# Transposed attention probabilities in the four widest query tiles: the second piece of each head is copied out of PSUM by VectorE, the first still by ScalarE

## The chip, the cores and the metric

The kernel runs on one core of a Trainium2 chip. The metric is the device time of one execution in microseconds, as the median of repeated executions. Times inside an execution come from one profiled execution, counted from its start.

## What is computed

One step of a streaming encoder layer, for a prompt of 1024 tokens and a sample of 64 tokens with 512 cached ones. The layer normalises the input, projects it to 2464 columns, runs three groups of heads side by side (the token mixer), projects their outputs back, and then runs a gated MLP with a short convolution. The change lies in the two groups of attention heads:

```python
def mla_fn(qa, qp):                       # 8 heads of softmax attention, block-causal
    s = (einsum("bqhd,bkhd->bhqk", qn, k_nope) + einsum("bqhd,bkd->bhqk", qr, kr_all)) * mla_scale
    w = softmax(where(mask, s, -1e30))
    return einsum("bhqk,bkhd->bqhd", w, v_mla)

def sb_fn(qa, qp):                        # 4 heads of stick-breaking attention, strictly causal
    zz = einsum("bqhd,bkhd->bhqk", qs, sk_all) * sb_scale
    log_beta = log_sigmoid(zz)
    log_1mb = where(mask, log_beta - zz, 0.0)
    after = cumsum(log_1mb, reverse=True) - log_1mb
    w = where(mask, exp(log_beta + after), 0.0)
    return einsum("bhqk,bkhd->bqhd", w, sv_all)
```

The third group, four heads of retention, shares the engines with them but not the changed code.

## The kernel before

Everything is in float32; large products are split into high and low parts. The stages follow one another: norm and input projection (to about 340 us), the token mixer (about 340 to 797 us), output projection, MLP, final norm. The change touches the mixer alone.

**Units.** The mixer goes through nine tiles of queries in the order `SEQ`: tile 0 is the sample, tiles 1 to 8 are the prompt's blocks of 128. A tile has twelve units, one per attention head, in the order `KINDS`: S M M S M M and so on, S for a stick-breaking head and M for a softmax head. Tile n (from 1 up) has n blocks of 128 keys, so tiles 5, 6, 7 and 8 have 640, 768, 896 and 1024 keys.

**Pieces.** The weights of a unit must be transposed before they multiply the values. TensorE does this block by block into a PSUM bank, up to four blocks at a time; such a group is a piece. Units of tiles 1 to 4 have one piece. Units of tile 0 and of tiles 5 to 8 have two: the first has four blocks, the second has one block in tiles 0 and 5, then 2, 3 and 4 blocks in tiles 6, 7 and 8. A piece is copied from PSUM into one of four slots of `pT` (L1176), and from there multiplied with the values (`weigh`, L2121).

**Steps.** All engines run the same loop over steps, written out by hand, and each works in program order. In step t, TensorE does `scores` of unit t (L2072 or L2076); `weigh` of the unit whose pieces were transposed in step t-1; `transposes` of one unit's pieces (L2101; an M unit two steps after its scores, an S unit five steps after); and one part of the front of the next tile (`front`: its projections and transposes, until tile 8 is prepared). Every third step (t mod 3 = 2) transposes an S unit; it is called an S step here. Every twelfth step (t mod 12 = 5) is also an S step, and after the S unit's two pieces it transposes the finished mix of the tile before as two more pieces, X0 and X1 (L2092, copied at L1169). This is called a mix step.

**Two PSUM banks for pieces.** Pieces alternate between banks 4 and 5, so the transposes of piece q wait until piece q-2 has been copied (`pieces_done`, L570). In a mix step X0 waits for the copy of the S unit's first piece, and X1 for that of its second.

**ScalarE in a step:** `softmax_exp` (L1136) or `stick_log` (L1148 to L1150) of unit t-1, `stick_weights` (L1156) of unit t-4, then `copy_piece` for all pieces of the step, then its share of the front.

**VectorE in a step:** `row_max` of unit t (L1600 to L1604) or `stick_logits` (L1616, L1617), both of which wait for the scores; `head_output` of the unit weighed in this step (L1639 to L1645); in S steps `stick_sums` of unit t-2 (L1626, and the scan L1629, which `order` prints as a SCALAR_TENSOR_TENSOR); then retention's output, in steps 103 to 105 the split of a weight tile (L1650), and the share of the front. GpSimd does one operation per S unit (L893) after the scan.

The lines in TensorE's loop that tie these together:

```python
def transposes(x):
    q = PIECE_NO[x]
    if q >= 2:
        pieces_done(pe, ORDER[q - 2])
...
def weigh(i):
...
    for k, (_, size, tile_) in enumerate(blocks):
        x = (kind, i, k // 4)
        if k % 4 == 0:
            pieces_done(pe, x)
```

Of the kernel before, what the change touches and what calls it, by code (L numbers as in the profile page):

```python
# [145 lines left out]
UNITS = [(n, kind, h) for n in range(NTILE) for kind, h in KINDS]  # L146
# [39 lines left out]
def key_blocks(n):  # L186

    if n == 0:
        return [(512 + P * j, P, 4 + j) for j in range(4)] + [(LP, LS, 8)]
    return [(P * j, P, j) for j in range(SEQ[n] + 1)]  # L190
# [28 lines left out]
PIECES = plan_pieces()  # L219
STEPS = len(PIECES)  # L220
ORDER = [x for step in range(STEPS) for x in PIECES[step]]
PIECE_NO = {x: q for q, x in enumerate(ORDER)}
W_NO = {x: w for w, x in enumerate(x for x in ORDER if x[0] != "X")}
N_PIECES = len(W_NO)
PV_ORDER = [x[1] for x in ORDER if x[0] != "X" and x[2] == 0]
# [54 lines left out]
def build(nc, I, O, stop_after=None):  # L280
# [4 lines left out]
    with ctx:  # L285
        def sem(name):
            return ctx.enter_context(nc.semaphore(name))
# [6 lines left out]
        bank = [psum[:, i, :] for i in range(8)]  # L294
# [100 lines left out]
        pT = s3("pT", [4, 4, P])  # L395
# [127 lines left out]
        s_wa = sem("stick_exponents_written")  # L523
        s_w = sem("stick_weights_written")
        s_tr = sem("piece_transposed")
        s_pt = sem("piece_copied")
        s_pv = sem("piece_weighed")
        s_o = sem("head_output_written")
        s_mst = sem("mixT_stored")
# [39 lines left out]

        def pieces_done(eng, x):  # L570

            eng.wait_ge(s_pt, PIECE_NO[x] + 1)

        class Chain:

# [339 lines left out]
        def _(act):  # L915
# [210 lines left out]
            def softmax_exp(i):  # L1126
# [3 lines left out]
                if j >= 3:  # L1130
                    before = max(x for x in range(i) if UNITS[x][1] == "M" and count_units("M", x) == j - 3)
                    nb = len(key_blocks(UNITS[before][0]))
                    act.wait_ge(s_tr, PIECE_NO["M", before, (nb + 3) // 4 - 1] + 1)
                if j >= 4:
# [4 lines left out]
            def stick_log(i):  # L1139
# [4 lines left out]
                if j >= 2:  # L1144
                    before = [x for x in range(i) if UNITS[x][1] == "S"][-2]
                    nb = len(key_blocks(UNITS[before][0]))
                    act.wait_ge(s_tr, PIECE_NO["S", before, (nb + 3) // 4 - 1] + 1)
                ch.link(act.activation(e, zsb[:r, j % 2, :w], ACT.Abs))  # L1148
# [9 lines left out]
            def copy_piece(x):  # L1158
                kind, i, j = x
                q = PIECE_NO[x]  # L1160
                act.wait_ge(s_tr, q + 1)
                src = bank[4 + q % 2].rearrange("p (k n) -> p k n", k=4)
                if kind == "X":
                    if i and j == 0:
                        act.wait_ge(s_mst, 16 * min(i, NTILE - 1))
                    r = rows_of(i)

                    out = mixT[:, 4 * j:4 * j + 4, :r] if i < NTILE - 1 else mix_raw[:, 4 * j:4 * j + 4, LP - P:LP]
                    act.activation(out, src[:, :, :r], ACT.Copy).then_inc(s_pt, 1)  # L1169
                    return  # L1170
                n, wn = UNITS[i][0], W_NO[x]
                r = rows_of(n)
                blocks = key_blocks(n)[4 * j:4 * j + 4]
                if wn >= 4:
                    act.wait_ge(s_pv, wn - 3)
                last = act.activation(pT[:, wn % 4, :len(blocks), :r], src[:, :len(blocks), :r], ACT.Copy)\  # L1176
                    if blocks[-1][1] == P else None
                if last is None:
                    if len(blocks) > 1:
                        act.activation(pT[:, wn % 4, :len(blocks) - 1, :r], src[:, :len(blocks) - 1, :r], ACT.Copy)  # L1180
                    last = act.activation(pT[:LS, wn % 4, len(blocks) - 1, :r], src[:LS, len(blocks) - 1, :r], ACT.Copy)
                last.then_inc(s_pt, 1)
# [21 lines left out]
            for step in range(-12, STEPS):  # L1204
                m, s = divmod(step + 12, 12)
                for lag, kind, do in ((1, "M", softmax_exp), (1, "S", stick_log), (4, "S", stick_weights)):
                    if 0 <= step - lag < len(UNITS) and UNITS[step - lag][1] == kind:
                        do(step - lag)
                for x in PIECES.get(step, []):
                    copy_piece(x)  # L1210
                if m == 0:
                    cache_copy(s)
                if m < NTILE:
                    front(m, s)
                if step - EARLY_SPLIT in range(3):
                    split_hi(0, step - EARLY_SPLIT, step - EARLY_SPLIT, first=True)
                if s == 0 and 0 < m <= NTILE:
                    group_rstd(m - 1)
# [88 lines left out]
            for t in range(NTILE):  # L1307
                r, i = ROWS[t], t % FIN_SLOTS
# [10 lines left out]
        def _(dve):  # L1319
# [300 lines left out]
            def stick_sums(i):  # L1620

                n = UNITS[i][0]
                r, w, j = rows_of(n), n_keys(n), count_units("S", i)
                e = esb[:r, j % 2, :w]
                dve.wait_ge(s_l, j + 1)
                ch.link(dve.scalar_tensor_tensor(out=e, in0=zsb[:r, j % 2, :w], scalar=0.0, in1=e, op0=ALU.max,  # L1626
                                                 op1=ALU.add))
                back = e[:, ::-1]
                dve.tensor_tensor_scan(back, back, zero[:r, :].broadcast_to([r, w]), 0.0, ALU.add, ALU.add).then_inc(s_c, 1)  # L1629

            def head_output(i):
# [4 lines left out]
                if kind == "M":  # L1636
                    j = count_units("M", i)
                    dve.wait_ge(s_p, j + 1)
                    ch.link(dve.reciprocal(rowsum[:r, j % 4, 1:2], rowsum[:r, j % 4, 0:1]))  # L1639
                    dve.wait_ge(s_pv, W_NO[kind, i, (nb + 3) // 4 - 1] + 1)  # L1640
                    dve.tensor_scalar(mixtok[:r, n % 2, 64 * h:64 * h + 64], o, rowsum[:r, j % 4, 1:2], None,
                                      ALU.mult).then_inc(s_o, 1)
                else:
                    dve.wait_ge(s_pv, W_NO[kind, i, (nb + 3) // 4 - 1] + 1)
                    dve.tensor_copy(mixtok[:r, n % 2, 768 + 64 * h:832 + 64 * h], o).then_inc(s_o, 1)  # L1645

            def split_lo(n3, raw, slot):

                dve.wait_ge(s_wh, 3 * n3 + raw + 1)
                dve.tensor_tensor(wt_lo[:, slot], wt_raw[:, raw], wt_hi[:, slot].bitcast(F32), ALU.subtract)\  # L1650
                    .then_inc(s_wlow, 1)
# [11 lines left out]
            for step in range(-12, STEPS):  # L1663
                m, s = divmod(step + 12, 12)
                if 0 <= step < len(UNITS):
                    (row_max if UNITS[step][1] == "M" else stick_logits)(step)
                for x in PIECES.get(step - 1, []):
                    if x[0] != "X" and x[2] == 0:
                        head_output(x[1])
                if 0 <= step - 2 < len(UNITS) and UNITS[step - 2][1] == "S":  # L1670
                    stick_sums(step - 2)
                if s == 0 and 0 < m <= NTILE:
                    retention_out(m - 1)
                if step - EARLY_SPLIT in range(3):
                    split_lo(0, step - EARLY_SPLIT, step - EARLY_SPLIT)
                if m == 0:
                    cache_copy(s)
                    late_vectors(s)
                if m < NTILE:
                    front(m, s)  # L1680
# [133 lines left out]
        def _(pe):  # L1814
# [265 lines left out]
            def transposes(x):  # L2080
                kind, i, j = x
                q = PIECE_NO[x]
                if q >= 2:
# [186 lines left out]
```

## Time and profile before

| | us |
|---|---|
| median of the runs shown (1717.59 to 1725.1) | 1717.87 |
| the profiled execution's own time | 1719.77 |
| its span in the profile | 1718.1 |

| engine | busy us over the span | share |
|---|---|---|
| TensorE, matmuls | 1643.7 | 96% |
| TensorE, weight loads (beside matmuls) | 1483.6 | 86% |
| VectorE | 1067.6 | 62% |
| ScalarE | 608.7 | 35% |
| GpSimd | 170.5 | 10% |

TensorE is the busiest engine over the whole span, and also in the stage of the change. Of the chain of work that ended last, 87% is TensorE, 5% ScalarE and 4% VectorE. The lists below are read so: PE is TensorE's matmuls, PEld its weight loads, DVE is VectorE, ACT is ScalarE; `[1.07 <-ACT pT L1176]` behind an instruction says that the engine stood idle for 1.07 us before it, until ACT had done line 1176. In a windows view the busy times of PE, PEld, DVE, ACT and POOL stand in this order, each with its count of instructions, and then the granted clock, the DMA engines' share and GB/s. The granted clock of TensorE is 1.00 at 2.4 GHz and 0.50 at 1.2 GHz.

### The profile page before, as it was taken

To read this page: it belongs to the slowest core of one execution; us is meant where nothing else is said; L and a number is where in the kernel's file an instruction comes from. 1 tells how busy PE (TensorE), PEld (TensorE's weight loads), DVE (VectorE), ACT (ScalarE), POOL (GpSimd) and SP (SyncE) were. 2 spreads that over 40 slices of the span, in tenths; PEclk is the share of its full clock that TensorE was granted. 3 is DMA by queue.
4 is the path that set the end of the run, shared out by engine and by line. 5 is a ranking of instruction groups with operands and counts; after the bars stand their busy time and mean duration, and the time that the engine had idled before them with its cause. 6 is when DMAs were issued, how large, how long until landed. Compare 5 with 4: busy or idle time off the path is not lost.

```text
span 1718.1 us, 27404 instructions
## 1 busy us (share of the span) xinstructions
PE 1643.7 (96%) x9986; PEld 1483.6 (86%) x9986; DVE 1067.6 (62%) x2325; ACT 608.7 (35%) x1199; POOL 170.5 (10%) x226
## 2 busy tenths in 40 slices
PE   6899999989999999998998999999999999999996
PEld 3599999646766777778998999999999999999996
DVE  3776655447676767666236665666666666665657
ACT  4621000236566667576135222222222222222213
POOL 0011111313222221111200000000000000000000
PEclk9899999979898999999999999999999999999999
DMA  9555555511111110035101111111111111111003
GB/s 332 195 155 160 173 161 167 178 37 42 61 48 48 49 48 5 13 124 197 50 26 48 39 50 37 37 61 37 49 37 39 59 37 49 37 47 51 12 1 117
DMA packets 114221, 133.61 MB, mean 78 GB/s; under 512 B 14954, under 2 KB 91545, under 8 KB 112793
## 3 DMA queue, kind: packets, MB, share of 16 engines
q1 hardware_dynamic: 110809, 121.76, 22.2%
q0 software_dynamic: 3328, 10.73, 1.8%
q8 instruction: 53, 0.87, 0.2%
q14 instruction: 31, 0.25, 0.0%
HBM read 107.47 MB, written 27.23 MB: 78 GB/s over the span
## 4 chain that ended last, share of the span: by engine, by line
PE 87%; ACT 5%; DVE 4%; issue 3%; DMA 0%; SPq 0%; ACTq 0%; DVEq 0%
PE psum L2152 34%; PE psum L2216 15%; PE psum L1918 11%; PE psum L2121 6%; PE psum L2072 3%; PE psum L2101 3%; PE psum L2076 2%; PE psum L2004 2%; PE psum L1946 1%; PE psum L1951 1%; PE psum L1822 1%; PE psum L1984 1%; DVE h_lo L1440 1%; ACT pT L1176 1%; PE psum L1844 1%
## 5 line engine op out<-in xcount | busy, mean ns | idle before, releaser
L2152 PE MATMUL psum<-act_hi,wt_parts 128*128 128x362 f32 (+1 forms) x2496 | 614.6, 328 | 9.4 <-DVE act_lo L1440 5.2
L1758 DVE SCALAR_TENSOR_TENSOR residual<-psum,mod,residual 128x364 f32<-128x364 f32 (+2 forms) x704 | 299.5, 493 | 257.6 <-PE psum L2216 257.6
L2152 PEld LDWEIGHTS psum<-act_hi,wt_parts 128*128 128x128 f32 x2496 | 441.1, 189 | 12.1 <-issue 6.8
L2152 PE MATMUL psum<-act_lo,wt_parts 128*128 128x362 f32 (+1 forms) x1248 | 408.1, 327 | 0.0
L2216 PE MATMUL psum<-u_hi,wt_parts 128*128 128x362 f32 (+1 forms) x1056 | 263.1, 330 | 3.0 <-issue 3.0
L2152 PEld LDWEIGHTS psum<-act_lo,wt_parts 128*128 128x128 f32 x1248 | 235.2, 188 | 0.0
L2216 PEld LDWEIGHTS psum<-u_hi,wt_parts 128*128 128x128 f32 x1056 | 188.0, 189 | 3.3 <-issue 3.3
L2216 PE MATMUL psum<-u_lo,wt_parts 128*128 128x364 f32 (+1 forms) x528 | 174.5, 330 | 0.0
L1918 PE MATMUL psum<-w_hi,h_hi 128*128 128x308 f32 x512 | 158.2, 309 | 2.7 <-DVE h_lo L1440 2.1
L1918 PE MATMUL psum<-w_lo,h_hi 128*128 128x308 f32 x512 | 156.7, 306 | 0.0
L1918 PE MATMUL psum<-w_hi,h_lo 128*128 128x308 f32 x512 | 156.1, 305 | 0.0
L1278 ACT ACTIVATE u_hi<-u_val 128x362 fp32r<-128x362 f32 (+1 forms) x66 | 33.4, 508 | 291.0 <-DVE u_val L1741 291.0
L1257 ACT ACTIVATE a_ext<-psum 128x364 f32<-128x364 f32 (+1 forms) x88 | 32.1, 392 | 224.9 <-PE psum L2152 224.9
L2121 PEld LDWEIGHTS psum<-v_mla,pT 128*128 128x128 f32 (+1 forms) x656 | 80.6, 190 | 32.1 <-issue 20.1
L1650 DVE TENSOR_TENSOR wt_parts<-wt_raw,wt_parts 128x1024 fp32r<-128x1024 f32 x74 | 91.0, 1232 | 21.7 <-ACT wt_parts L1197 21.7
L1176 ACT ACTIVATE pT<-psum 128x512 f32<-128x512 f32 (+3 forms) x156 | 69.3, 476 | 98.5 <-PE psum L2101 98.3
L1918 PEld LDWEIGHTS psum<-w_hi,h_hi 128*128 128x128 f32 x512 | 97.1, 190 | 4.8 <-DVE h_lo L1440 2.5
L2216 PEld LDWEIGHTS psum<-u_lo,wt_parts 128*128 128x128 f32 x528 | 100.3, 190 | 0.0
L1918 PEld LDWEIGHTS psum<-w_hi,h_lo 128*128 128x128 f32 x512 | 96.8, 189 | 0.0
L1918 PEld LDWEIGHTS psum<-w_lo,h_hi 128*128 128x128 f32 x512 | 96.8, 189 | 0.0
L2121 PE MATMUL psum<-v_mla,pT 128*128 128x64 f32 (+1 forms) x656 | 82.1, 271 | 12.9 <-ACT pT L1176 10.5
L2072 PE MATMUL psum<-kT,qT 96*128 96x512 f32 (+4 forms) x224 | 86.4, 498 | 1.2 <-DVE zsb L1617 1.2
(236 smaller groups left out, 2221.3 us busy)
## 6 DMA issues: line engine op xcount, KB each, us to landing
wt_raw<-in_w_up SPq DMA_DIRECT2D x44, 512.0 KB, 3.9
ada_raw<-in_w_ada SPq DMA_DIRECT2D x32, 512.0 KB, 3.9
wt_raw<-in_w_down SPq DMA_DIRECT2D x22, 512.0 KB, 4.4
w_raw<-in_w_in SPq DMA_DIRECT2D x16, 616.0 KB, 5.5
z_scratch<-z_out POOLq DMA_DIRECT2D x64, 154.0 KB, 3.1
z_in<-z_scratch SPq DMA_DIRECT2D x8, 1232.0 KB, 5.3
ada_first<-in_w_ada SPq DMA_DIRECT2D x16, 512.0 KB, 11.6
xT_scratch<-xT SPq DMA_DIRECT2D x1, 4352.0 KB, 18.4
```

The source lines that it names most:

```text
L1176: last = act.activation(pT[:, wn % 4, :len(blocks), :r], src[:, :len(blocks), :r], ACT.Copy)\
L1278: act.activation(u_hi[:, slot, a:b], u_val[:, c % 2, :b - a], ACT.Copy).then_inc(s_uh, 1)
L1650: dve.tensor_tensor(wt_lo[:, slot], wt_raw[:, raw], wt_hi[:, slot].bitcast(F32), ALU.subtract)\
L1758: last = dve.scalar_tensor_tensor(out=res[:, d, a:b], in0=bank[4 + q % 4][:, a - CHUNKS[c][0]:b - CHUNKS[c][0]], scalar=mod[:, 40 + d, whi ...
L1918: last = pe.matmul(out[:r, 0:ZG], hh[:, k, P * t:P * t + r], ww[:, slot, k, :], start=(k == 0 and m == 0), stop=(k == KT - 1 and m == 2))
L2004: last = pe.matmul(b7[:r, 0:384], qnT[:, k, :r], w_uq[:, k, 384 * (s - 2):384 * (s - 1)], start=(k == 0), stop=(k == 2))
L2072: last = pe.matmul(out, qT[:QD, slot, h, :r], kT[:QD, h, first + a:first + b], start=True, stop=True)
L2076: last = pe.matmul(out, sqT[lo:lo + 64, slot, h // 2, :r], skT[lo:lo + 64, h // 2, first + a:first + b], start=True, stop=True)
L2101: last = pe.transpose(out[:size, P * k:P * k + r], src[:, col - first:col - first + size], ident[:r, :r])
L2121: last = pe.matmul(bank[pv_bank(v)][:r, 64 * (v % 8):64 * (v % 8) + 64], pT[:size, W_NO[x] % 4, k % 4, :r], vals, start=(k == 0), stop=(k ...
L2152: last = pe.matmul(out[:, :b - a], ww[:, slot, P * k:P * k + P], aa[:, k, a:b], start=(k == 0 and m == 0), stop=(k == KT - 1 and m == 2))
L2216: last = pe.matmul(bank[4 + q % 4][:, :b - a], ww[:, ring, P * d:P * d + P], uu[:, slot, a:b], start=(m == 0), stop=(m == 2))
```

## The change

Second pieces of units in tiles 5 to 8 (48 in all, twelve a tile: 32 of M units and 16 of S units) are copied by VectorE with one `tensor_copy`, under a semaphore of its own. ScalarE keeps the first pieces, all pieces of tile 0, and X0 and X1. VectorE makes its copy after `head_output` and, in S steps, after `stick_sums`; retention's output, weight splits and front come behind it.

```diff
+def by_vector(x):
+
+    return x[0] != "X" and x[2] == 1 and UNITS[x[1]][0] > 0
+
+
+COPY_NO = {x: q for part in (False, True) for q, x in enumerate(x for x in ORDER if by_vector(x) == part)}
...
-        s_pt = sem("piece_copied")
+        s_pt = sem("piece_copied_by_scalar")
+        s_ptD = sem("piece_copied_by_vector")
...
-            eng.wait_ge(s_pt, PIECE_NO[x] + 1)
+            eng.wait_ge(s_ptD if by_vector(x) else s_pt, COPY_NO[x] + 1)
...
                 for x in PIECES.get(step, []):
-                    copy_piece(x)
+                    if not by_vector(x):
+                        copy_piece(x)
...
+            def copy_piece(x):
+
+                _, i, j = x
+                n, wn = UNITS[i][0], W_NO[x]
+                blocks = len(key_blocks(n)[4 * j:4 * j + 4])
+                dve.wait_ge(s_tr, PIECE_NO[x] + 1)
+                dve.wait_ge(s_pv, wn - 3)
+                dve.tensor_copy(pT[:, wn % 4, :blocks, :],
+                                bank[4 + PIECE_NO[x] % 2].rearrange("p (k n) -> p k n", k=4)[:, :blocks, :])\
+                    .then_inc(s_ptD, 1)
...
                 if 0 <= step - 2 < len(UNITS) and UNITS[step - 2][1] == "S":
                     stick_sums(step - 2)
+                for x in PIECES.get(step, []):
+                    if by_vector(x):
+                        copy_piece(x)
                 if s == 0 and 0 < m <= NTILE:
                     retention_out(m - 1)
```

No matmul, weight load, transpose or DMA is added, removed or moved on TensorE, GpSimd or the DMA queues.

VectorE in the mix step of tile 8, before; `maxes` belongs to `row_max`, `mixtok` to `head_output`, `esb` to `stick_sums`, and the last three rows to the next step:

```order
L1600 MEMSET psum 64x64 [waits scores_multiplied]
L1603 TENSOR_REDUCE maxes<-psum 128x1 [waits softmax_exp_written,vector_chain]
L1604 TENSOR_SCALAR maxes<-maxes 128x1 [waits vector_chain]
L1639 RECIPROCAL rowsum<-rowsum 128x1 [waits softmax_exp_written]
L1641 TENSOR_SCALAR mixtok<-psum,rowsum 128x64 [waits piece_weighed,vector_chain]
L1626 SCALAR_TENSOR_TENSOR esb<-zsb,esb 128x1024 [waits stick_log_written]
L1629 SCALAR_TENSOR_TENSOR esb<-esb,zero 128x1024 [waits vector_chain]
L1616 COPY zsb<-psum 128x896 [waits stick_exponents_written,scores_multiplied]
L1617 TENSOR_TENSOR zsb<-psum,causal_sb 128x128
L1645 COPY mixtok<-psum 128x64 [waits piece_weighed]
```

The same place on VectorE after (line numbers are higher by 10 to 24):

```order
L1610 MEMSET psum 64x64 [waits scores_multiplied]
L1613 TENSOR_REDUCE maxes<-psum 128x1 [waits softmax_exp_written,vector_chain]
L1614 TENSOR_SCALAR maxes<-maxes 128x1 [waits vector_chain]
L1649 RECIPROCAL rowsum<-rowsum 128x1 [waits softmax_exp_written]
L1651 TENSOR_SCALAR mixtok<-psum,rowsum 128x64 [waits piece_weighed,vector_chain]
L1636 SCALAR_TENSOR_TENSOR esb<-zsb,esb 128x1024 [waits stick_log_written]
L1639 SCALAR_TENSOR_TENSOR esb<-esb,zero 128x1024 [waits vector_chain]
L1664 COPY pT<-psum 128x512 [waits piece_weighed,piece_transposed]
L1626 COPY zsb<-psum 128x896 [waits stick_exponents_written,scores_multiplied]
L1627 TENSOR_TENSOR zsb<-psum,causal_sb 128x128
L1655 COPY mixtok<-psum 128x64 [waits piece_weighed]
```

The copy of the S unit's second piece (L1664) now stands behind the two operations of `stick_sums`, and ahead of the next step's `stick_logits`.

ScalarE around the same mix step, before; the copies of one step's two pieces are printed as one row with x2:

```order
L1176 ACTIVATE pT<-psum 128x512 [waits piece_weighed,piece_transposed] x2
L1136 ACTIVATE prob,rowsum<-psum,maxes 128x1024 [waits head_output_written,piece_transposed,maximum_ready]
L1176 ACTIVATE pT<-psum 128x512 [waits piece_weighed,piece_transposed] x2
L1169 ACTIVATE mixT<-psum 128x512 [waits mixT_stored,piece_transposed]
L1169 ACTIVATE mixT<-psum 128x512 [waits piece_transposed]
L1136 ACTIVATE prob,rowsum<-psum,maxes 128x1024 [waits head_output_written,piece_transposed,maximum_ready]
```

And after:

```order
L1185 ACTIVATE pT<-psum 128x512 [waits piece_weighed,piece_transposed]
L1145 ACTIVATE prob,rowsum<-psum,maxes 128x1024 [waits head_output_written,piece_transposed,maximum_ready]
L1185 ACTIVATE pT<-psum 128x512 [waits piece_weighed,piece_transposed]
L1178 ACTIVATE mixT<-psum 128x512 [waits mixT_stored,piece_transposed]
L1178 ACTIVATE mixT<-psum 128x512 [waits piece_transposed]
L1145 ACTIVATE prob,rowsum<-psum,maxes 128x1024 [waits head_output_written,piece_transposed,maximum_ready]
```

One copy per step is gone from ScalarE; its two copies of the mix (L1178) follow the first piece's copy at once.

## Rows read from the trace of the kernel before

**Rows 1.** Windows view, tiles 5 to 8: stretch, busy (x) by engine, clock, DMA.

```profile
570.00:795.00 225.00, 216.71 (x1376) 166.15 (x1375) 148.99 (x312) 150.74 (x286) 46.03 (x38) 1.00 0.17 53
```

**Rows 2.** Waits, 570 to 795 us: in total, times, longest.

```profile
ACT pT L1176 <- PE psum L2101: 57.7, 33, 4.2
PE psum L2121 <- ACT pT L1176: 4.8, 9, 1.1
PE psum L2092 <- ACT pT L1176: 1.7, 4, 0.6
```

**Rows 3.** Groups by shape, 560 to 795 us: busy us, mean ns, idle before.

```profile
L1176 ACT ACTIVATE pT<-psum 128x512 f32<-128x512 f32 x61 | 34.8, 591 | 57.7 <-PE psum L2101 57.7
...
L1645 DVE COPY mixtok<-psum 128x64 f32<-128x64 f32 x18 | 3.9, 215 | 4.9 <-PE psum L2121 4.9
...
L1616 DVE COPY zsb<-psum 128x512 f32<-128x512 f32 x4 | 2.7, 684 | 0.0
...
L1544 DVE COPY skT<-psum 128x256 f32<-128x256 f32 x3 | 1.2, 416 | 0.0
```

**Rows 4.** Timeline, mix step of tile 8: start, duration, engine, line, operation.

```profile
751.80 1.04 PE L2101 MATMUL psum<-ident_sb,esb 128*128 128x128 f32 x8
753.10 1.15 PE L2092 MATMUL psum<-ident_sb,mixtok 128*128 128x128 f32 x8 [0.25 <-ACT pT L1176]
...
753.53 2.29 DVE L1629 TENSOR_TENSOR_SCAN esb<-esb,zero 128x1024 f32<-128x1024 f32 x1
```

**Rows 5.** Timeline, mix step of tile 5.

```profile
582.59 1.09 PE L2092 MATMUL psum<-ident_sb,mixtok 128*128 128x128 f32 x8 [0.58 <-ACT pT L1176]
583.02 1.49 DVE L1629 TENSOR_TENSOR_SCAN esb<-esb,zero 128x640 f32<-128x640 f32 x1
```

**Rows 6.** Timeline, the last two S steps with sums (104 and 107).

```profile
769.47 2.00 PE L2121 MATMUL psum<-sv,pT 128*128 128x64 f32 x16
...
765.67 1.23 DVE L1650 TENSOR_TENSOR wt_parts<-wt_raw,wt_parts 128x1024 fp32r<-128x1024 f32 x1 [2.86 <-ACT wt_parts L1197]
...
770.01 2.29 DVE L1629 TENSOR_TENSOR_SCAN esb<-esb,zero 128x1024 f32<-128x1024 f32 x1
...
782.66 1.97 PE L2121 MATMUL psum<-sv,pT 128*128 128x64 f32 x16 [0.34 <-ACT pT L1176]
...
783.00 2.29 DVE L1629 TENSOR_TENSOR_SCAN esb<-esb,zero 128x1024 f32<-128x1024 f32 x1
```

**Rows 7.** Timeline, where TensorE or ScalarE was late before (steps 85, 97, 106).

```profile
676.34 1.52 PE L2121 MATMUL psum<-v_mla,pT 128*128 128x64 f32 x12 [0.79 <-ACT pT L1176]
...
732.47 1.06 ACT L1148 ACTIVATE esb<-zsb 128x1024 f32<-128x1024 f32 x1 [0.33 <-DVE zsb L1617]
...
779.47 1.97 PE L2121 MATMUL psum<-v_mla,pT 128*128 128x64 f32 x16 [1.07 <-ACT pT L1176]
```

**Rows 8.** Windows view, three of the mixer's six stretches at the lower clock.

```profile
363.20:380.30 17.10, 15.96 (x49) 8.04 (x50) 7.75 (x15) 8.18 (x19) 2.84 (x3) 0.50 0.27 90
...
482.70:486.10 3.40, 3.40 (x14) 2.98 (x14) 2.99 (x6) 1.41 (x5) 1.00 (x1) 0.50 0.64 223
520.20:530.40 10.20, 10.20 (x35) 7.25 (x36) 6.19 (x13) 5.26 (x14) 1.27 (x1) 0.50 0.36 134
```

**Rows 9.** Timeline, idle TensorE before one such stretch, and later without one.

```profile
520.10 1.41 PE L2121 MATMUL psum<-v_mla,pT 128*128 128x64 f32 x6 [1.76 <-DVE mixtok L1641]
...
798.09 0.57 PE L2152 MATMUL psum<-act_hi,wt_parts 128*128 128x364 f32 x2 [2.02 <-DVE act_lo L1686]
```

**Rows 10.** Groups at the lower clock (520.2 to 530.4), then the higher (530.5 to 560).

```profile
L2121 PE MATMUL psum<-v_mla,pT 128*128 128x64 f32 x11 | 2.6, 402 | 1.8 <-DVE mixtok L1641 1.8
...
L2072 PE MATMUL psum<-kT,qT 96*128 96x512 f32 x2 | 1.9, 1061 | 0.0
...
L2121 PE MATMUL psum<-v_mla,pT 128*128 128x64 f32 x44 | 5.8, 274 | 0.8 <-ACT pT L1176 0.8
L2072 PE MATMUL psum<-kT,qT 96*128 96x512 f32 x10 | 5.1, 593 | 0.0
```

## The prediction

> **What bounds the kernel now.** I read the windows of the changed stage first, then its waits, then the order of instructions in its steps. Nothing outside tiles 5 to 8 is touched, and there TensorE is busy for 216.7 of 225 us at the full clock, ScalarE and VectorE for about 150 each [rows 1]. So TensorE sets the end, and only what makes it wait, or no longer wait, moves the time. In the waits, ScalarE's copies wait for the transposes 33 times, 57.7 us in total; the other way round, TensorE waits for ScalarE's copies 4.8 us before products with the values and 1.7 us before transposes of the mix [rows 2]. That 6.5 us is all that faster copies can give back, even if every wait went away. The third thing to see is what VectorE is doing when a second piece is ready, since the copy queues there behind it.
>
> **What the change removes and adds.** ScalarE loses 48 copies, VectorE gains 48. The shapes on ScalarE take up to 591 ns (four blocks). VectorE's copies out of PSUM take 215 ns for 64 columns, 416 for 256 and 684 for 512 [rows 3]; on the line through these, 128 columns take 0.28 us and 384 take 0.55. These are the prices that I use: 0.28, 0.42, 0.55 and 0.68 us in tiles 5, 6, 7 and 8. The bounds are close (0.22 and 0.69 for all tiles), and throughput is not in question: twelve copies in each of four tiles come to 23 us of VectorE, which has 76 us free in the stage [rows 1]. What counts is when the copy can start.
>
> In **M steps** it starts in time. VectorE has finished the row maximum and the head output when the transposes end, and the product with the second piece comes a whole scores operation later. I cost these 32 copies at nothing on TensorE, since those scores hide them.
>
> In **S steps** VectorE's queue is row maximum, head output, and the two operations of the sums, and the copy stands behind the scan. In the mix step of tile 8 the transposes of the S unit start at 751.80 and are over by 752.8, but the scan runs from 753.53 to 755.82 [rows 4]. The copy then ends at 756.5. (An instruction starts about a tenth before the one ahead of it is done, and a waiting engine goes on about a tenth after; these cancel and I leave both out.) Two things on TensorE wait for it.
>
> First, **X1 in the mix steps**. The eight transposes of the mix started at 753.10 [rows 4], so the second four at about 753.6, half of the group's 1.15 us later. Now they need the bank that VectorE frees at 756.5: a stall of 2.9 us. In tile 5 the group starts at 582.59, X1 at 583.0, the scan ends at 584.51 and the copy at 584.8 [rows 5]: 1.8 us. Tiles 6 and 7, worked the same way, lie between with 2.1 and 2.5. TensorE has nothing else to do, for its queue is in order and the next scores stand behind X1. The four together: **+9.3 us**.
>
> Second, **the product with the second piece**, which starts 0.9 us after its group (half of the sixteen matmuls). In step 107 the group starts at 782.66 and the second half at 783.5; the scan ends at 785.29 and the copy at 786.0 [rows 6]: 2.4 us. In step 104 it is 770.4 against 772.30 + 0.68 = 773.0, so 2.6; but there the maximum started late because of a weight split at 765.67 that had waited for ScalarE [rows 6], and ScalarE gets to it about 0.5 us sooner without its second copy: 2.1. Step 98 gives 0.9 by the same reckoning. In the other S steps the next tile's front lies between transposes and product and hides most: four come out at 0.1 to 0.4, together 1.0, the rest below zero. Together: **+6.4 us**.
>
> One more loss: in step 97 ScalarE's logarithm waited 0.33 us for VectorE's logits [rows 7], TensorE's product then for ScalarE. The three-block copy before those logits delays that chain by its 0.55 us: **+0.5**.
>
> **What it gives back.** Where the copies were late behind ScalarE's four long operations, the first piece still comes from ScalarE, in the same place of its queue. It comes sooner only by the copy that is gone from the step before (0.27 to 0.5 us), or because TensorE itself is later. The 0.79 us in step 85 [rows 7] shrink by 0.4, a like wait in step 73 by 0.3; the 1.07 us in step 106 [rows 7] vanish, since the stall of step 104 lies ahead of them, and 0.4 of a wait in step 109 for the same reason: **-2.2 us**. The bounds of this term are 0 and -6.5.
>
> The sum of stalls is 9.3 + 6.4 + 0.5 - 2.2 = **+14.0 us**.
>
> **The clock.** In the mixer's earlier, narrower tiles the granted clock fell to 0.50 six times, for 3.4 to 17.1 us; the shortest and the two longest stand in [rows 8], the other three lasted 6.8. Each fall came within a few us of the start or end of an idle stretch of TensorE of 1.0 to 1.8 us, as the one from 520.2, just after 1.76 us of idleness [rows 8, 9]. In tiles 5 to 8 it never fell [rows 1], though TensorE once idled for 1.07 us [rows 7]; and 2.02 us before 798.09, ahead of dense work, brought no fall [rows 9]. So idleness of this length can do it, and need not. The change makes six stalls of 1.8 to 2.9 us and one of 0.9 in this stage. I take four falls of the middle length, 6.8 us. At the lower clock a matmul with the values takes 402 ns instead of 274 and scores of 512 columns 1061 instead of 593 [rows 10], 1.5 to 1.8 times as long, so about 0.38 of a low stretch is lost: 2.6 us each, **+10.4 us**. The bounds are no fall (0) and seven falls of 10.2 us (+27).
>
> Forecast: 14.0 + 10.4 = +24.4 us. The profiled execution took 1719.8 us, 1.9 above the median; it goes to 1744.2, and the median of 1717.9 to **1742**.
>
> **The rivals.**
>
> (1) The clock holds. Everything as above, without falls: +14.0, 1732. For it: none in these tiles so far, and 2.02 us once without one. Against it: six falls in the same stage after shorter idleness.
>
> (2) Sharing pays. Neither engine is full [rows 1], so two engines empty the banks at once, TensorE's waits for copies vanish, and no new one comes. The result is between -2.2 and -6.5, so 1711 to 1716. It needs the copy in S steps to be done before X1 starts, which in tile 8 means 753.6, where the scan alone ends at 755.82 [rows 4]; VectorE would have to run its sums more than two microseconds sooner, and they follow scores and a product that TensorE ends no sooner. That is the point from which it decides, and the rows are against it. The Trainium skill, "TensorEngine Tiling (Array Packing)", section "PSUM Bottleneck", advises to use both ScalarE and VectorE for emptying PSUM. By that rule alone this rival would be the outcome; the trace agrees only as far as M steps go, since both engines have free time, but not at the same moments.
>
> (3) The copy is placed but not felt: the stalls are there, yet half of them fall on time that TensorE loses anyway in the same steps, and no clock falls. +7, 1725. Against it: TensorE's idle time in the stage is 8.3 of 225 us [rows 1], and little of it follows a mix step directly.
>
> (4) Worse: a late VectorE also delays row maxima and logits, ScalarE's chain follows, and the clock falls at each stall. +14 and +27, some 1759. Against it: VectorE waits for scores in most M steps and so catches up.
>
> That the change does not do what it says can be left out: the instructions stand in the new order on both engines.
>
> **How the numbers follow.** Forecast (two to six falls) 0.55, 1735 to 1753; the clock holds 0.25; sharing pays 0.06; half felt 0.08; worse 0.06. The predicted time is 1742. The range takes in the second case and the upper end of the first: 1729 to 1757, and leaves out 0.2. About half a percent (8.6 us) is what a measurement of this kernel can tell from no change; half felt and most of sharing lie within it. Of sharing I give 0.02 to a gain beyond it, though its bound ends 2 us short; so faster 0.02, the same 0.12, slower 0.86.
>
> **What would show it.** In the profile after: on the mix steps' L2092 (now a higher line) TensorE waiting for VectorE's copy of `pT`, four times, 1.8 to 2.9 us, 9 us in total. Products with the values waiting for the same copy in steps 98, 104 and 107, 5 to 6 us in total. ScalarE's last copy of the mix later by the same amount. VectorE's new copies at 0.28 to 0.68 us each. Stretches at 0.50 in the windows of 570 to 810 us, two to six of them. And the end of the mixer, where the first projection matmul starts (798.09 before [rows 9]), later by the whole difference, while everything behind it takes as long as before. It would be wrong if TensorE passed X1 without a wait, if VectorE's sums ran sooner than before, or if the copies took a microsecond.

## The result and the profile after

The changed kernel takes **1744.89 us**, median of 4 runs (1739.33 to 1745.79), against 1717.73 for the kernel before. The ratio is 1.0141, with a 95% interval of 1.0107 to 1.0175: slower by 1.4%. (It is that of the means, 1743.7 and 1719.5, for one run of the kernel before took 1725.1 us.) The prediction said 1742, in a range of 1729 to 1757. The profiled execution took 1745.79 us, 26.0 more than that of before.

The lines of the changed code are higher by 9 to 24 in the kernel after: X0 and X1 are L2116, products with the values L2145, transposes of pieces L2125, scores L2096 and L2100, ScalarE's copy L1185, VectorE's new copy L1664, its sums L1636 and its scan L1639.

First the windows view of the stage, as in [rows 1], and under it the four stretches of the stage in which the granted clock was at its lower level:

```profile
570.00:822.00 252.00, 231.86 (x1395) 175.36 (x1393) 174.34 (x368) 138.64 (x245) 45.54 (x39) 0.96 0.16 50
587.10:590.50 3.40, 3.40 (x9) 2.17 (x9) 0.00 (x0) 0.60 (x1) 3.14 (x6) 0.50 0.23 70
703.20:706.60 3.40, 2.90 (x8) 2.00 (x9) 0.44 (x1) 0.60 (x1) 2.07 (x1) 0.50 0.00 0
771.50:781.70 10.20, 10.20 (x31) 6.86 (x30) 2.21 (x4) 4.11 (x7) 0.67 (x1) 0.50 0.75 204
809.00:812.40 3.40, 3.40 (x17) 3.10 (x17) 0.23 (x1) 0.76 (x2) 1.65 (x1) 0.50 0.00 0
```

TensorE stands idle for 20.1 us of these 252 (252 - 231.86) where it was 8.3 of 225, and the clock is at 0.50 for 20.4 us where it never was. Both parts of the forecast are there. Where the idleness comes from is in the waits of 570 to 815 us (in total, times, longest):

```profile
ACT pT L1185 <- PE psum L2125: 76.0, 35, 6.0
...
PE psum L2116 <- DVE pT L1664: 8.1, 4, 2.7
...
PE psum L2145 <- DVE pT L1664: 5.1, 5, 2.2
```

Two kinds of wait that did not exist before: four times X1 waits for VectorE's copy, 8.1 us, and five times a product does, 5.1 us (three of these products are of S units; two, of 0.81 and 0.32 us, are of M units). In the same stretch these two lines stand further down, to set against the 4.8 and 1.7 us of [rows 2]:

```profile
PE psum L2145 <- ACT pT L1185: 2.5, 6, 0.7
...
PE psum L2116 <- ACT pT L1185: 1.7, 4, 0.6
```

The mix step of tile 8 shows how the wait arises. TensorE's timeline, after (start, duration, engine, line, operation; in brackets the idle time ahead of it and what ended it):

```profile
765.73 1.04 PE L2125 MATMUL psum<-ident_sb,esb 128*128 128x128 f32 x8
767.02 0.66 PE L2116 MATMUL psum<-ident_sb,mixtok 128*128 128x128 f32 x4 [0.25 <-ACT pT L1185]
770.38 0.65 PE L2116 MATMUL psum<-ident_sb,mixtok 128*128 128x128 f32 x4 [2.70 <-DVE pT L1664]
770.97 3.34 PE L2100 MATMUL psum<-skT,sqT 64*128 64x512 f32 x4
```

And VectorE's in the same step:

```profile
766.20 1.22 DVE L1636 SCALAR_TENSOR_TENSOR esb<-zsb,esb 128x1024 f32<-128x1024 f32 x1
767.45 2.29 DVE L1639 TENSOR_TENSOR_SCAN esb<-esb,zero 128x1024 f32<-128x1024 f32 x1
769.66 0.67 DVE L1664 COPY pT<-psum 128x512 f32<-128x512 f32 x1
```

The transposes end at 766.8, the bank could be emptied then, but VectorE works on the sums until 769.7. In [rows 4] the eight transposes of X0 and X1 ran through in one group of 1.15 us; now they are two groups with 2.70 us between them. The scores behind them take 3.34 us instead of the 1.98 that the same four take elsewhere, for the clock has just fallen.

The other place is step 107:

```profile
805.61 1.08 PE L2145 MATMUL psum<-sv,pT 128*128 128x64 f32 x8 [0.34 <-ACT pT L1185]
808.87 1.88 PE L2145 MATMUL psum<-sv,pT 128*128 128x64 f32 x8 [2.19 <-DVE pT L1664]
```

The first eight matmuls take 1.08 us, the second eight 1.88 at the lower clock. In [rows 6] the sixteen were one group of 1.97 us.

The new copies themselves cost what was assumed. Groups by shape, 570 to 822 us (busy us, mean ns, idle before):

```profile
L1664 DVE COPY pT<-psum 128x512 f32<-128x512 f32 x12 | 8.2, 683 | 5.6 <-PE psum L2125 5.6
L1664 DVE COPY pT<-psum 128x384 f32<-128x384 f32 x12 | 6.6, 547 | 1.6 <-PE psum L2125 1.6
L1664 DVE COPY pT<-psum 128x256 f32<-128x256 f32 x12 | 4.9, 411 | 0.4 <-PE psum L2125 0.4
L1664 DVE COPY pT<-psum 128x128 f32<-128x128 f32 x12 | 3.3, 276 | 0.0
```

The mixer's end, TensorE's first projection matmul:

```profile
824.24 0.56 PE L2176 MATMUL psum<-act_hi,wt_parts 128*128 128x364 f32 x2 [2.02 <-DVE act_lo L1710]
```

It stood at 798.09 in [rows 9], so all 26.15 us arise before it; from here to the end it is 919.8 us against 920.0. Of the 26.15, 2.2 lie ahead of tile 5, in code that was not touched, where the stretches at the lower clock fell otherwise in the two executions. **The changed stage accounts for 23.97 us**, from 225.23 to 249.20, taken from the first weight load of step 63's transposes to that matmul. In the experiments "the stage" is this stretch.

### The profile page after: what moved, and what is told of

It is laid out like the page before. It is cut to its first block, busy times and chain, and to the rows that moved or that the text cites. A ratio compares the mean times of both kernels' runs of the same rounds, so it can differ in the third digit from the quotient of the medians.

```text
span 1744.1 us, 27404 instructions
## 1 busy us (share of the span) xinstructions
PE 1660.0 (95%) x9986; PEld 1491.6 (86%) x9986; DVE 1091.4 (63%) x2373; ACT 595.2 (34%) x1151; POOL 169.7 (10%) x226
## 4 chain that ended last, share of the span: by engine, by line
PE 54%; DVE 3%; issue 2%; ACT 1%; DVEq 0%; ACTq 0%
PE psum L2176 34%; PE psum L2240 15%; PE psum L2145 2%; PE psum L2125 1%; DVE act_lo L1450 1%; PE psum L2096 1%; DVE a_ext L1437 1%; PE psum L2100 0%; ACT a_ext L1323 0%; DVE pT L1664 0%; DVE esb L1636 0%; DVE wt_raw L1825 0%; PE psum L2191 0%; PE psum L2028 0%; ACT act_hi L958 0%
## 5 line engine op out<-in xcount | busy, mean ns | idle before, releaser
L2145 PEld LDWEIGHTS psum<-v_mla,pT 128*128 128x128 f32 (+1 forms) x656 | 80.6, 190 | 32.7 <-issue 19.9
L2145 PE MATMUL psum<-v_mla,pT 128*128 128x64 f32 (+1 forms) x656 | 82.7, 271 | 12.3 <-ACT pT L1185 8.7
L1185 ACT ACTIVATE pT<-psum 128x512 f32<-128x512 f32 (+3 forms) x108 | 53.7, 498 | 118.1 <-PE psum L2125 118.0
L2096 PE MATMUL psum<-kT,qT 96*128 96x512 f32 (+4 forms) x224 | 88.7, 509 | 1.2 <-DVE zsb L1627 1.2
```

The costliest lines, as they stand in the source:

```text
L2096: last = pe.matmul(out, qT[:QD, slot, h, :r], kT[:QD, h, first + a:first + b], start=True, stop=True)
L2145: last = pe.matmul(bank[pv_bank(v)][:r, 64 * (v % 8):64 * (v % 8) + 64], pT[:size, W_NO[x] % 4, k % 4, :r], vals, start=(k == 0), stop=(k ...
```

## The experiments

Each makes one small edit to the kernel after, or, where that is said, to the kernel before. The theory throughout is that of the prediction: the place of the copy in VectorE's queue makes TensorE wait in S steps, and these waits bring the clock down. The rivals are that the copies as such, or M steps, cost the time.

**Which of the copies.** The first kernel leaves only the M units' 32 copies on VectorE, the second only the S units' 16:

```diff
-    return x[0] != "X" and x[2] == 1 and UNITS[x[1]][0] > 0
+    return x[0] == "M" and x[2] == 1 and UNITS[x[1]][0] > 0
```

> Only the 32 second pieces of M units are copied by VectorE; the 16 of S units go back to ScalarE. Theory (the copy waits behind the scan of the sums, in S steps alone): no wait of TensorE for a VectorE copy over 0.3 us, no stretch at the lower clock between 570 and 800 us, time within 3 us of the kernel before (1715 to 1720). Rival (more work on VectorE delays its maxima and logits, whatever the step): two thirds of the loss, some 1735.

Measured: 1716.78 us, ratio 0.9991 (0.9979 to 1.0003), no change that can be told. The stage took 223.42 us, 1.8 less than before, at the full clock:

```profile
570.00:796.00 226.00, 217.42 (x1382) 168.15 (x1381) 163.81 (x350) 144.94 (x263) 44.52 (x37) 1.00 0.18 59
```

So 32 of the 48 copies alone cost nothing, and more work on VectorE is not in itself the cause.

```diff
-    return x[0] != "X" and x[2] == 1 and UNITS[x[1]][0] > 0
+    return x[0] == "S" and x[2] == 1 and UNITS[x[1]][0] > 0
```

> Only the 16 second pieces of S units are copied by VectorE. Theory: nearly all of the loss of the changed kernel, 1738 to 1747, with four waits of 1.5 to 2.7 us before the second half of the mix's transposes and three to seven before second halves of products. Rival (amount of VectorE work): a third of the loss, some 1727.

Measured: 1754.41 us, ratio 1.0203 (1.0176 to 1.0229), more than the whole change and more than either theory expected. The whole loss comes from the 16 copies; the surplus comes from the clock, which this kernel's windows show at the lower level in much longer stretches than in the kernel after (two more of 3.4 us are not shown; together they take 57 us of the stage):

```profile
744.50:758.20 13.70, 13.70 (x45) 9.66 (x45) 5.67 (x7) 4.70 (x9) 2.35 (x1) 0.50 0.01 1
768.40:782.10 13.70, 12.58 (x36) 8.16 (x37) 2.58 (x5) 4.66 (x7) 2.34 (x1) 0.50 0.61 173
809.40:836.70 27.30, 24.20 (x103) 22.78 (x104) 7.65 (x19) 10.80 (x20) 2.35 (x1) 0.50 0.22 82
```

The first follows a wait in step 97 for ScalarE's copy of the first piece. It is 0.72 us in the kernel after, where TensorE has just lost 0.81 us in step 96, and 1.74 us here, where it comes to the product sooner:

```profile
743.68 2.46 PE L2145 MATMUL psum<-v_mla,pT 128*128 128x64 f32 x14 [1.74 <-ACT pT L1185]
```

**The same copies, one place further ahead.** All 48 stay on VectorE, but in each step the copies stand before the sums:

```diff
+                for x in PIECES.get(step, []):
+                    if by_vector(x):
+                        copy_piece(x)
                 if 0 <= step - 2 < len(UNITS) and UNITS[step - 2][1] == "S":
                     stick_sums(step - 2)
...
-                for x in PIECES.get(step, []):
-                    if by_vector(x):
-                        copy_piece(x)
```

> All 48 copies stay on VectorE, but in S steps the copy is placed ahead of the two operations of the sums. Theory: the transposes end about when the head output does, so the copy ends under a microsecond later than ScalarE's did; the four waits of the mix shrink from 8.1 us in total to under 1, those of the products go, no low clock after 570 us; 1714 to 1720. The sums then start 0.3 to 0.7 us later, which nothing on TensorE waits for. Rival (VectorE's work or its PSUM reads cost): still over 1730.

Measured: 1719.58 us, ratio 1.0015 (0.9994 to 1.0036). The loss of 27 us is gone by reordering two operations. VectorE in the mix step of tile 8, then TensorE there:

```profile
750.97 0.69 DVE L1664 COPY pT<-psum 128x512 f32<-128x512 f32 x1 [0.52 <-PE psum L2125]
751.58 1.22 DVE L1636 SCALAR_TENSOR_TENSOR esb<-zsb,esb 128x1024 f32<-128x1024 f32 x1
752.82 2.29 DVE L1639 TENSOR_TENSOR_SCAN esb<-esb,zero 128x1024 f32<-128x1024 f32 x1
```

```profile
751.18 1.19 PE L2116 MATMUL psum<-ident_sb,mixtok 128*128 128x128 f32 x8 [0.25 <-ACT pT L1185]
```

X0 and X1 are one group again, with the 0.25 us ahead of X0 that was there before. This is the plainest evidence that the place in the queue is the cause. The copies are not quite free, though: the profiled stage takes 227.85 us, 2.6 more than before, at the full clock, in waits of at most 1.4 us in other steps. The times cannot tell this from nothing. The Trainium skill, "TensorEngine Tiling (Array Packing)", section "PSUM Bottleneck", advises to use both ScalarE and VectorE for emptying PSUM. Here that neither helps nor hurts when the copy stands in time (1.0015, and 0.9991 for M units alone), and costs 1.4% when it does not.

**The mix steps alone, and all but them.** One kernel leaves on VectorE only the S copies of the four mix steps (units 60, 72, 84, 96), the other all copies but these four:

```diff
-    return x[0] != "X" and x[2] == 1 and UNITS[x[1]][0] > 0
+    return x[0] == "S" and x[2] == 1 and UNITS[x[1]][0] > 0 and x[1] % 12 == 0
```

> VectorE copies only the four second pieces of the S units in the mix steps. Theory: the four waits alone, 8.1 us measured in the changed kernel, and two to three falls of the clock behind them, 2 to 7 us: 1727 to 1734. Rival (the products with second pieces, not the mix, carry the loss): under 1722.

Measured: 1734.45 us, ratio 1.0093 (1.0065 to 1.0120), just above what was expected. TensorE's idle times before X1 are 1.50, 1.74, 2.17 and 2.70 us, as in the kernel after. Each step is longer than before by 0.2 us more than its idle time. Together that is 8.9 us; the rest of the 14.6 us by which the stage is longer is the clock, lower for 3.4 us from within tile 6's wait on and for 10.2 us behind tile 8's:

```profile
635.60:639.00 3.40, 2.76 (x7) 1.92 (x8) 0.58 (x2) 0.60 (x1) 2.80 (x6) 0.51 0.00 0
761.90:772.10 10.20, 10.20 (x31) 6.86 (x30) 1.51 (x3) 3.84 (x7) 0.79 (x1) 0.50 0.74 203
```

```diff
-    return x[0] != "X" and x[2] == 1 and UNITS[x[1]][0] > 0
+    return x[0] != "X" and x[2] == 1 and UNITS[x[1]][0] > 0 and not (x[0] == "S" and x[1] % 12 == 0)
```

> VectorE copies all second pieces but the four of the S units in the mix steps. Theory: the second halves of products in S steps cost 5 us (0.9 in step 98, 1.4 in 104, 2.4 in 107, 0.6 in three others), M steps about nothing, one fall of the clock near the end 1.5 to 3 us: 1722 to 1728. Together with the run of the mix steps alone (16.7 us over the kernel before) this should give the changed kernel's 27. Rival (the mix steps carry all): within 2 us of the kernel before.

Measured: 1732.33 us, ratio 1.0072 (1.0048 to 1.0095), above the expectation. The stalls of the products were about 5.5 us. What was missed is the clock: in the profiled run, the longest at 1740.88, it falls for 3.4 us behind step 98 and for 6.8 at step 104, and stays low from step 107 to the mixer's end. How long it was low in the other eight runs (1729.45 to 1739.52) is not known.

```profile
794.80:822.00 27.20, 24.33 (x103) 22.90 (x104) 8.93 (x21) 9.74 (x18) 2.28 (x1) 0.50 0.22 83
```

The two halves add to 1.65%, the whole is 1.41%, within the sum of the intervals.

**Is it the idleness that lowers the clock?** TensorE gets something to do in the mix steps: extra matmuls into X0's bank, ahead of X0's transposes, which overwrite them. They are two or three in each mix step and take about as long as the wait did:

```diff
+                    if j == 0:
+                        for width in {4: (512, 384), 5: (512, 512), 6: (512, 512, 256), 7: (512, 512, 512)}.get(i, ()):
+                            pe.matmul(out[:, :width], ident[:], v_mla[:, 0, :width], start=True, stop=True)
```

> The changed kernel, with two or three products of 128x512 (1.5 to 2.6 us) put ahead of X0 in each mix step, into the bank that X0 overwrites: TensorE works through most of the stall and X1 starts when it did. Theory (stalls of two microseconds bring the falls): no low stretch after the mix steps (the changed kernel had 3.4, 3.4 and 10.2 us there, worth 8 us), so 1735 to 1740, faster than the changed kernel though it does more. Rival (the falls come by themselves, or the loss is in the stalls alone): 1743 to 1748.

Measured: 1744.21 us, ratio 1.0133 (1.0092 to 1.0173); expected was 4 to 9 us less, and this is where the rival stood. The mix steps alone did what the theory says. In tile 8's the wait has become work, and the next scores run at the full clock, 1.98 us instead of 3.34 (L2117 is the extra work, three matmuls that the trace counts as six; the lines behind it are higher by 3):

```profile
758.17 2.84 PE L2117 MATMUL psum<-v_mla,ident_sb 128*128 128x512 f32 x6 [0.25 <-ACT pT L1185]
760.85 1.34 PE L2119 MATMUL psum<-ident_sb,mixtok 128*128 128x128 f32 x8
762.12 1.98 PE L2100 MATMUL psum<-skT,sqT 64*128 64x512 f32 x4
```

But the gain was given back later, at the waits of steps 104 (1.39 us) and 107 (2.19 us), which the edit leaves alone:

```profile
781.40:784.80 3.40, 3.40 (x9) 1.84 (x8) 3.40 (x6) 2.32 (x3) 0.31 (x1) 0.50 1.15 297
795.00:822.30 27.30, 24.06 (x102) 22.64 (x103) 9.04 (x21) 9.47 (x18) 2.35 (x1) 0.50 0.21 80
```

So the next kernel adds to the fill that the S copies of steps 104 and 107 (units 99 and 102) go back to ScalarE:

```diff
-    return x[0] != "X" and x[2] == 1 and UNITS[x[1]][0] > 0
+    return x[0] != "X" and x[2] == 1 and UNITS[x[1]][0] > 0 and x[:2] not in (("S", 99), ("S", 102))
```

> The changed kernel with the products ahead of X0, and with the second pieces of the S units of steps 104 and 107 back on ScalarE, so that the last steps stall no more than before. The run with these products alone stood at 1744 because the clock fell to 0.50 for 27 us in the last steps. Theory (that stretch is brought on by the waits of 1.4 and 2.2 us in steps 104 and 107): no low stretch after 570 us; mix steps 8.9, other S steps 1.5, M steps about 0.5: 1727 to 1731. Rival (the last steps fall by themselves once the run arrives there at another moment): 1736 to 1745.

Measured: 1730.94 us, ratio 1.0068 (1.0047 to 1.0089), as expected. The clock holds through the stage:

```profile
570.00:808.00 238.00, 227.49 (x1399) 170.64 (x1398) 169.81 (x359) 139.14 (x246) 46.14 (x38) 1.00 0.16 51
```

The stage is 10.5 us longer than before: 8.9 in the mix steps, about 1.5 in the products of the other S steps, and nothing in sum in the rest. Taking away two waits of 1.39 and 2.19 us took 13 us off the stage. With that, the fall in the last steps is tied to these two waits together; which of the two it needs was not tried.

The fill on the kernel with the mix steps' four copies alone:

> As the run of the mix steps alone (16.5 us over the kernel before, 17 us at the lower clock in its profile), with two or three products of 128x512 put ahead of X0 in each mix step, so that TensorE works through the stall. Theory (8.9 us are the stalls themselves, the rest is the clock that they bring down): no low stretch between 570 us and the end of the mixer, 1725 to 1729. Rival (the loss is in the stalls alone, or falls come elsewhere instead, as in the run with all copies and these products): 1733 to 1737.

Measured: 1732.6 us, ratio 1.0074 (1.0039 to 1.0110), inconclusive. Six runs lie in two groups, three at 1725 to 1728 us and three at 1737. The profiled one (1728.16) has no low stretch in the stage, and its stage is 8.95 us longer than before, all of it in the four mix steps, as the theory wants:

```profile
570.00:804.00 234.00, 224.05 (x1389) 168.94 (x1388) 148.54 (x315) 150.08 (x282) 45.97 (x38) 1.00 0.16 50
```

The runs at 1737 have a mean granted clock of 0.97 over their span instead of 0.98. Where it was low is not known, since they were not profiled. It need not be the stage: of 24 runs of the kernel before, taken beside the next two kernels, five lie apart at 1727 to 1729 us, the others at 1715 to 1722.

**A better version?** Before the change, ScalarE's first pieces came late in every sixth step (t mod 6 = 1), behind the logarithm's three operations. The first kernel is the kernel before with these three operations moved behind the copies and the front, up to step 97; the second has the M copies on VectorE besides:

```diff
+                late = step % 6 == 1 and 0 < step < 100
...
-                    if 0 <= step - lag < len(UNITS) and UNITS[step - lag][1] == kind:
+                    if 0 <= step - lag < len(UNITS) and UNITS[step - lag][1] == kind and not (late and lag == 1):
...
+                if late:
+                    stick_log(step - 1)
```

> The kernel before, with ScalarE's order changed in every sixth step (t mod 6 = 1, up to step 97): the weights of the stick units, then the copy of the pieces, its share of the front, and only then the three operations of the logarithm, which used to stand ahead of the copy. Theory (TensorE's waits for copies come from what stands ahead of them in ScalarE's queue, not from the number of copies): most of the waits before products in these steps go (8 in the earlier tiles of 0.6 to 1.4 us, 3 in the later ones), and some of the falls behind them: 1700 to 1712. Rival (ScalarE is simply full there, the wait moves to the sums or the next copy): within 3 us of the kernel before.

> The same order on ScalarE, and second pieces of M units on VectorE as in the run of M units alone. Theory: 0 to 2 us under the run without the VectorE copies, since the waits are those of first pieces. Rival (sharing pays once the order is right): over 3 us under it.

Measured: 1724.29 us, ratio 1.0030 (0.9998 to 1.0061), and with the M copies 1721.8, ratio 1.0004 (0.9982 to 1.0025). The first forecast (1700 to 1712) failed. Of its rival the mechanism held, for the wait moved on, though the median lies 6 us above the kernel before and not within 3; the ten runs spread from 1713 to 1735, and the profiled one has the clock at 0.50 for 6.8 us of the stage. ScalarE now reads the scores of an M unit in PSUM later, and the next S unit's scores wait for their bank, here 1.29 us (the scores of S units are L2079 in this kernel):

```profile
527.60 1.72 PE L2079 MATMUL psum<-skT,sqT 64*128 64x512 f32 x2 [1.29 <-ACT prob L1136]
```

The second kernel is 2.5 us under the first, between what its theory and its rival said, and the intervals overlap, so it decides nothing. No version was measurably faster than the kernel before.

## Why the prediction was right, point by point

**X1 in the mix steps: right.** Forecast 1.8, 2.1, 2.5 and 2.9, together 9.3 us. The idle times are 1.51, 1.74, 2.17 and 2.70 and each step is 0.2 us longer than that: in one group the eight transposes overlap and take 1.15 us [rows 4], in two groups they take 0.66 and 0.65. Together that is 8.9 us, each step measured in a kernel in which no fall blurs it. The copy's place behind the scan and its duration (683 ns against the assumed 0.68) were the two numbers that decided it.

**Products in S steps: right in kind, 1.1 us too much.** Forecast 6.4, measured 5.3: step 107 gave 2.4 as forecast, step 98 0.85 (0.9), step 104 1.4 where 2.1 was forecast, and the four others 0.7 for 1.0. (Step 107's 2.4 is its 2.19 us of idleness and the 0.2, for a fall blurs it in every kernel that has it.) The mis-sized term is step 104, for which I let VectorE be half a microsecond earlier. TensorE and then VectorE there:

```profile
791.21 1.10 PE L2145 MATMUL psum<-sv,pT 128*128 128x64 f32 x8
793.49 1.10 PE L2145 MATMUL psum<-sv,pT 128*128 128x64 f32 x8 [1.17 <-DVE pT L1664]
```

```profile
790.56 2.29 DVE L1639 TENSOR_TENSOR_SCAN esb<-esb,zero 128x1024 f32<-128x1024 f32 x1
```

The scan starts 0.65 us ahead of the product, where in [rows 6] it started 0.54 us behind it. So VectorE is 1.2 us earlier against TensorE, which is itself late by then, and 2.6 - 1.2 is the measured 1.4.

**M steps and the rest: a sum that came out small by two errors.** Against "I cost these 32 copies at nothing on TensorE" stand 3.5 us of losses (0.5 of which I had put on step 97). TensorE waits 0.81 us for the second piece in step 96:

```profile
744.34 1.00 PE L2145 MATMUL psum<-v_mla,pT 128*128 128x64 f32 x8
746.15 0.88 PE L2145 MATMUL psum<-v_mla,pT 128*128 128x64 f32 x6 [0.81 <-DVE pT L1664]
```

There VectorE has a long share of the front ahead of the copy, and stands later because of the S steps. When the S copies are not on VectorE, M steps lose nothing (the stage is 1.8 us shorter in the first experiment), so these losses come from the two together. A loss as large, 0.97 us, is in no product at all, but in TensorE's front of step 84:

```profile
677.55 0.63 PE L2008 MATMUL psum<-ident_sb,z_in 128*128 128x128 f32 x4 [0.78 <-issue]
```

The trace names nothing that ended this wait. By the program these transposes need the bank that VectorE's front of step 83 empties; its last read of it (L1588) stands behind that step's S copy and ends at 677.45, 0.1 us ahead of them. The same 0.78 us stands in all five kernels that leave this S copy behind the sums, and not in those with the M copies or the four mix copies alone. The prediction named what waits for the copy itself; that TensorE's front waits for what stands behind it on VectorE, it had at nothing. The step that failed is that I looked at M steps and the front as if the S steps before them left VectorE's queue as it was. Against the losses stand 3.0 us of gains, the 1.07 us of step 106 [rows 7] among them; TensorE's waits for ScalarE before products fell by 2.3 us, from 4.8 [rows 2] to 2.5, where 2.2 was forecast. Net it is +0.5 where I had 0.5 - 2.2 = -1.7.

**The clock: right in sum, by two opposite errors.** Four falls were forecast, four came, each near the end of a stall: those of 1.51, 2.17 and 2.70 us in mix steps and that of 2.19 in step 107. I took 6.8 us each; they lasted 3.4, 3.4, 10.2 and 3.4, so 20.4 us instead of 27. But what such a stretch costs was too small: 23.97 - 8.9 - 5.3 - 0.5 leaves 9.3 us, or 0.45 of its length, where I had 0.38 and so 10.4 us. In the four other profiles with falls at S copies (stalls taken as 8.9 in the mix steps and 5.3 in products, where the kernel has them, and nothing else) this share comes out between 0.35 and 0.41. That the four add up so closely is luck: in these four it was 13.7 to 57 us of the stage at the lower clock, and with the S copies alone some 23 us of loss, near the upper bound of the term (27).

**The rivals.** That the clock holds (1732) would have been right for the stalls: 14.7 us is what they cost, and the kernel with the fill and without the last two waits shows a stage without falls, 10.5 us longer. Sharing pays: it does not, but it costs nothing that the times can tell either, once the copy stands ahead of the scan. Half felt: no, the stalls of X1 came to 8.9 of the 9.3 us forecast. Worse: the chain that it names shows in the kernel with S copies alone, at 1754. In step 97 ScalarE's logarithm waits 0.66 us for VectorE's logits there, twice the 0.33 of [rows 7], and TensorE's product 1.74 us for ScalarE.

**What stays open.** A fall followed some of the waits and not others: in the kernel after it came with the mix steps of tiles 5, 7 and 8, in the kernel with the four mix copies alone with tiles 6 and 8, with the same waits. And after step 107 the clock was back in 3.4 us once and stayed low for 27 us in three other kernels, with the same 2.19 us of idleness. The 2.02 us of idleness before the projection likewise brought no fall before the change [rows 9], and one of 3.4 us in two of the kernels here (from 809.7 us with the four mix copies alone, from 808.0 with the fill and without the last two waits). The runs do not tell what decides between these.

## What to carry to other kernels

Before work is moved to an engine with free time, look at what stands ahead of it in that engine's queue at the moment its input is ready, and who waits for its output: here the change cost 27 us with 16 of its copies behind a scan, and with the same copies ahead of it nothing that the times can tell. Ask too who waits for the work that now stands behind the copy. If the bank that a copy frees is needed at once by the bounding engine, the copy belongs ahead of all work that nobody is waiting for. A stall of the bounding engine can cost more than its own length, since TensorE's clock may fall with it (here, with stalls of up to 2.70 us, 24 us in all for 14.7 us of stalls in the kernel after, 37.5 for about as much with the S copies alone): give that part a term and a wide range.

## What the runs showed of the hardware

In three kernels the granted clock stood at 0.50 for 27 us from the stall of 2.19 us at the end of the stage on, though TensorE was busy for 24 of these and no later wait was longer than 2 us; it rose only when the dense projection had begun. Earlier stalls had brought shorter falls in all three, so no run shows what that stall does by itself. A stall costs about 0.2 us more than its idle time: 1.72, 1.96, 2.39 and 2.87 us in the four mix steps for 1.50, 1.74, 2.17 and 2.70 of idleness, each in a kernel in which no fall blurs it. Work that serves nothing, put in place of the idle time, kept the clock up in the mix steps, but did not shorten them (8.95 us over the kernel before, against 8.9 for the waits).
